# First block entered with undivided rows, and one weight remainder moved ahead of a rotation

### Which function is being tuned?

```python
for i in range(DEPTH):                                   # first block
    h = rmsnorm(x, ln1_g[i]) @ w_in[i]                   # IN_COLS columns: fq fk fv ff dq dk dv c_q c_kv k_r
    (fq, fk, fv, ff, dq, dk, dv, c_q, c_kv, k_r) = jnp.split(h, split_points, axis=-1)
    ...                                                  # three kinds of attention, w_o, residual
    x = x + (jax.nn.silu(g) * u) @ w_down[i]
...
def hybrid_mixer(xn, w_in, ret_g, hgrn_g, w_out, lb):    # second block
    proj = xn @ w_in                                     # 18 blocks of 256 columns here
    q = rotary(to_heads_2(rq, RET_HEADS), pos)
    k = rotary(to_heads_2(rk, RET_HEADS), pos) * (RET_HEAD_DIM ** -0.5)
    ...                                                  # retention and HGRN2 scans, w_out
```

### Which lines change?

Three things move.

1. In the first block TensorE turns the raw rows, and the split out of PSUM follows with the gain alone. The squares, the power and a table of roots by column are made later, behind the first products; each result is multiplied by the root when it leaves PSUM (by a table for tiles whose columns are tokens, by a per-row scale for the others). Some of the copies out of PSUM change between ACT and DVE.
2. The two latent products take all first-by-first parts ahead, then first by rest, then rest by first; the load of the gate columns is issued earlier; the filler products ahead of the first block's products are partly replaced.
3. In the mixers the remainder of the last item stands ahead of the third rotation, and ACT issues the last two exchanges one item earlier.

```diff
+FIRST_BANK = [(0, 1, 2, 3), (6, 7, 2, 3)]
+ENTRY_BY_DVE = [(0, 1), (4, 5)]
...
# ScalarE
+            act.dma_start(wf, w["w_in"][0].rearrange("(k p) n -> p k n", p=P)[:, :, 768:772]).then_inc(wu_loaded, 16)
             act.wait_ge(s_small, SMALL)
-            squares(act, BY_ROWS, None, sumsq)
...
                 if lay:
-                    squares(act, BY_HALVES, lambda i: (x_out, past(x_out) - 3 + i), sumsq)
-                scale_last_tokens(act, past, 0)
+                    act.dma_start(wf, w["w_in"][lay].rearrange("(k p) n -> p k n", p=P)[:, :, 768:772]).then_inc(wu_loaded, 16)
+                else:
+                    split_round(act, past, 0)
                 act.wait_ge(s_par, 2 * (lay + 1))
-                act.dma_start(wf, w["w_in"][lay].rearrange("(k p) n -> p k n", p=P)[:, :, 768:772]).then_inc(wu_loaded, 16)
-                if lay == 0:
-                    split_round(act, past, 0)
-                turn_split_act(act, past, 0, 0, par[:, C_LN1:C_LN1 + 8])
+                turn_split_act(act, past, 0, 0, par[:, C_LN1:C_LN1 + 8], FIRST_BANK[lay], ENTRY_BY_DVE[lay])
...
                 last.then_inc(rounded, 1)
+                if lay:
+                    squares(act, BY_HALVES, lambda i: (x_out, past(x_out) - 3 + i), sumsq)
+                else:
+                    squares(act, BY_ROWS, None, sumsq)
+                    for dst, src in lambda_rows():
+                        act.dma_start(dst, src).then_inc(s_lamr, 16)
+                split_round(act, past, 2)
...
+                    if (lay, j) == (0, FF_STEPS - 1):
+                        split_round(act, before(lay + 1), 0)
...
-                    if i in (15, 16):
-                        exchange_halves(i - 13)
+                    if i in (14, 15):
+                        exchange_halves(i - 12)
# VectorE
-                norm_dve(dve, past, 0)
...
-                turn_split_dve(dve, past, 0, 0, par[:, C_LN1:C_LN1 + 8],
-                               (lambda: split_rest(dve, past, 0)) if lay == 0 else None)
+                gain, banks, by_dve = par[:, C_LN1:C_LN1 + 8], FIRST_BANK[lay], ENTRY_BY_DVE[lay]
+                for k in range(KD):
+                    if k == (0, 2)[lay]:
+                        for i in by_dve:
+                            split_first_dve(dve, past, 0, gain, i, banks)
+                    if k == 2 and lay == 0:
+                        split_rest(dve, past, 0)
+                    split_rest_dve(dve, past, 0, gain, k, banks, by_dve)
                 split_rest(dve, past, 1)
...
+                mean_squares_dve(dve, past, 0)
+                nc.vector.tensor_copy(root_rows, rs.unsqueeze(2).broadcast_to([P, TT, P])).then_inc(root_table, 1)
                 split_rest(dve, past, 2)
+                dve.wait_ge(root_table, past(root_table) + 2)
+                nc.vector.tensor_copy(root_cols, psum[:, 1, 0:S]).then_inc(root_table, 1)
...
-                    if BEFORE_LEVELS + it < N_IN2 and (it or not lay):
+                    if BEFORE_LEVELS + it < N_IN2 - 1 and (it or not lay):
                         rest_of_weights(BEFORE_LEVELS + it)
+                    if it == LEVELS:
+                        rest_of_weights(N_IN2 - 1)
                     if (lay, it) == (0, 10):
                         normalise_first_rows(BY_ROWS[2:])
                     if it >= 7:
                         rotate(it - 7)
# TensorE
-            idle_products(3, IDLE_PRODUCTS["first rows"])
+            for b in range(4):
+                turn_bank(b, X, FIRST_BANK[0][b]).then_inc(turned, 1)
...
                 if lay:
-                    idle_products(7, IDLE_PRODUCTS["first block"])
-                turn_normed(pe, past, 0, 0)
+                    for b in range(4):
+                        pe.wait_ge(x_out, past(x_out) - (2 if b < 2 else 0))
+                        turn_bank(b, X, FIRST_BANK[lay][b]).then_inc(turned, 1)
...
                 for i in range(2):
                     latents(i)
+                pe.wait_ge(root_table, past(root_table) + 1)
+                for t in range(TT):
+                    last = nc.tensor.transpose(psum[:, 1, t * P:(t + 1) * P], root_rows[:, t, :], ident)
+                last.then_inc(root_table, 1)
```

More of the change, by code:

```diff
@@ L50 @@
              ("fq", 0, 256), ("fk", 256, 256)]
-IN_OWNER = ["dve", "dve", "act", "dve", "act", "act", "dve", "act", "dve", "act", "dve"]
+IN_OWNER = ["dve", "dve", "dve", "dve", "act", "dve", "dve", "act", "act", "dve", "dve"]
 IN_COUNT = [IN_OWNER[:i + 1].count(IN_OWNER[i]) for i in range(len(IN_BLOCKS))]
@@ L268 @@
     "mla_weights_loaded": (80, 0, 0), "sums_of_squares": (16, 16, 0), "mean_squares": (2, 2, 0),
-    "rms_ready": (2, 2, 0), "first_tokens_normalised": (2, 0, 0), "last_tokens_normalised": (2, 4, 0),
-    "root_rows_then_table": (2, 3, 0),
+    "rms_ready": (2, 2, 0), "last_tokens_normalised": (0, 4, 0),
+    "root_rows_then_table": (5, 3, 0),
     "up_products_scaled": (22, 0, 0), "turned_in_psum": (13, 13, 0), "turned_first_parts_by_dve": (4, 0, 0), "turned_first_parts_by_act": (12, 1, 0),
@@ L724, in squares @@
                                      accum_out=ss[:, t, at + 1:at + 2]).then_inc(done, quarters(chunks[n:n + 1]))
[L726 to L730, removed]
         def mean_squares_dve(dve, past, n, parts=0):
@@ L735, in mean_squares_dve @@
             dve.wait_ge(rms, past(rms) + n + 1)
[L737 to L741, removed]
         def norm_pool(pool, past, n):
@@ L745, in norm_pool @@
             pool.tensor_tensor(rs, rs, expo[:, 0:TT], ALU.pow).then_inc(rms, 1)
[L747 to L753, removed]
         def turn_bank(b, rows=None, bank=None):
@@ L850, in turn_mixed_rest, with turn_split_act @@
                                     XT1[:, 2 * b:2 * b + 2, :].bitcast(F32), ALU.subtract).then_inc(xt_rest, 1)
[L852 to L859, removed]
+        def turn_split_act(act, past, n, nth, gain, banks=(0, 1, 2, 3), by_dve=(0, 1)):
+            for k in range(KD):
+                if k not in by_dve:
+                    act.wait_ge(turned, past(turned) + 4 * n + k // 2 + 1)
+                    nc.scalar.activation(XT1[:, k, :], psum[:, banks[k // 2], (k % 2) * S:(k % 2 + 1) * S], ACT.Copy,
+                                         scale=gain[:, k:k + 1]).then_inc(xt1_act, 1)
@@ new lines, in split_first_dve, with split_rest_dve @@
+        def split_first_dve(dve, past, n, gain, k, banks):
+            dve.wait_ge(turned, past(turned) + 4 * n + k // 2 + 1)
+            nc.vector.tensor_scalar(XT1[:, k, :], psum[:, banks[k // 2], (k % 2) * S:(k % 2 + 1) * S], gain[:, k:k + 1], None,
+                                    ALU.mult).then_inc(xt1_dve, 1)
+        def split_rest_dve(dve, past, nth, gain, k, banks, by_dve):
+            if k in by_dve:
+                dve.wait_ge(xt1_dve, past(xt1_dve) + 2 * nth + by_dve.index(k) + 1)
+            else:
+                dve.wait_ge(xt1_act, past(xt1_act) + 6 * nth + (k | 1) + 1 - sum(i < k for i in by_dve))
+            nc.vector.scalar_tensor_tensor(out=XT2[:, k, :], in0=psum[:, banks[k // 2], (k % 2) * S:(k % 2 + 1) * S],
+                                           scalar=gain[:, k:k + 1], in1=XT1[:, k, :].bitcast(F32),
+                                           op0=ALU.mult, op1=ALU.subtract).then_inc(xt_rest, 1)
@@ L860, in turn_split_dve @@
+        def turn_split_dve(dve, past, n, nth, gain):
             for k in range(2):
-                nc.vector.tensor_scalar(XT1[:, k, :], psum[:, 0, k * S:(k + 1) * S], gain[:, k:k + 1], None,
-                                        ALU.mult).then_inc(xt1_dve, 1)
+                split_first_dve(dve, past, n, gain, k, (0, 1, 2, 3))
             for k in range(KD):
[L864 to L872, removed]
+                split_rest_dve(dve, past, nth, gain, k, (0, 1, 2, 3), (0, 1))
         def over(v):
@@ L1210, in exchange_rope, with copied_by_act @@
                         act.dma_start(dst[a:a + half], src[b:b + half]).then_inc(done, 16)
-                def copied_by_act(i, dst, k):
+                def copied_by_act(i, dst):
                     act.wait_ge(proj, past(proj) + projected_with(i))
-                    nc.scalar.activation(dst, block_out(i).rearrange("p (a b) -> p a b", a=2), ACT.Copy,
-                                         scale=k).then_inc(free_act, 1)
-                split_round(act, past, 2)
+                    for t in range(TT):
+                        last = nc.scalar.activation(dst[:, t], block_out(i)[:, t * S:(t + 1) * S], ACT.Copy, scale=rs[:, t:t + 1])
+                    last.then_inc(free_act, 1)
+                act.wait_ge(rms, past(rms) + 1)
                 act.wait_ge(proj, past(proj) + 2)
@@ L1221, in _ @@
                         act.wait_ge(lat_sq, past(lat_sq) + t)
-                    nc.scalar.activation(junk, block_out(t)[:, 0:Q_RANK], ACT.Square,
+                    nc.scalar.activation(junk, block_out(t)[:, 0:Q_RANK], ACT.Square, scale=rs[:, t:t + 1],
```

(112 more changed lines are left out.)

10 lines of the change are left out of this document (3 added, 7 removed).

### What did one profiled run look like?

The page is one execution under the profiler, slowest core; times in us unless marked ns, Lnnn a source line. Parts: engine busy times, 40 slices in busy tenths (PEclk is TensorE's granted clock), DMA queues, the critical chain, the costliest instruction groups (busy, mean ns, idle before and its releaser), DMA issues.

```text
span 1888.2 us, 25915 instructions
## 1 busy us (share of the span) xinstructions
PE 1477.6 (78%) x11064; PEld 1108.9 (59%) x11064; DVE 789.1 (42%) x1239; ACT 577.9 (31%) x910; POOL 59.9 (3%) x56
## 2 busy tenths in 40 slices
PE   8999999999999999896545455479999654545546
PEld 7999999899999899882211112149988211111212
DVE  4667777656777798640100101019964010010101
ACT  4556554465555575330000000017532000000001
POOL 0010000001000000100000000002010000000000
PEclk9999999999999999998877778789999886777868
DMA  9317555442665294599999999998469999999997
GB/s 309 125 48 251 178 188 183 131 140 78 224 201 179 82 293 158 209 364 431 431 428 430 429 431 428 430 400 265 145 227 358 429 431 428 431 428 431 429 430 317
DMA packets 173672, 563.20 MB, mean 298 GB/s; under 512 B 12592, under 2 KB 132902, under 8 KB 145782
## 3 DMA queue, kind: packets, MB, share of 16 engines
q1 hardware_dynamic: 163510, 551.49, 75.0%
q10 hardware_dynamic: 10048, 10.05, 1.8%
HBM read 558.04 MB, written 1.05 MB: 296 GB/s over the span
## 4 chain that ended last, share of the span: by engine, by line
PE 44%; issue 23%; DMA 19%; PEld 7%; DVE 5%; ACT 2%; POOL 0%; ACTq 0%; SPq 0%; POOLq 0%; DVEq 0%; PEldq 0%
PE psum L2644 8%; PE psum L2892 5%; DMA ring<-in_w_down 4%; DMA arena<-in_w_gate 4%; DMA ring<-in_w_up 3%; PE psum L2614 3%; PE psum L2591 2%; PE psum L2593 2%; PE psum L2592 2%; PE psum L2747 2%; PE psum L2509 2%; PE psum L2874 2%; PEld psum L2614 2%; DMA arena<-in_w_up 2%; DMA ring<-in_w_in 2%
## 5 line engine op out<-in xcount | busy, mean ns | idle before, releaser
L2892 PE MATMUL psum<-ring,arena 128*32 128x512 f32 (+1 forms) x1600 | 280.2, 693 | 202.3 <-DMA ring<-in_w_down 78.3
L2892 PE MATMUL psum<-arena 128*32 128x512 f32 x1024 | 204.9, 696 | 146.2 <-DMA ring<-in_w_up 40.6
L2892 PEld LDWEIGHTS psum<-ring,arena 128*32 128x32 f32 x1600 | 70.5, 128 | 351.6 <-issue 349.0
L921 DVE TENSOR_TENSOR W<-ring,W 128x2048 fp32r<-128x2048 f32 (+1 forms) x92 | 206.4, 2243 | 113.9 <-ACT W L902 113.6
L2240 DVE TENSOR_TENSOR arena<-arena,psum 128x512 f32<-128x512 f32 x16 | 11.0, 689 | 455.3 <-PE psum L2892 455.3
L2591 PE MATMUL psum<-XT,W 128*128 128x256 f32 x704 | 199.9, 284 | 0.2
L2593 PE MATMUL psum<-XT,W 128*128 128x256 f32 x704 | 199.1, 283 | 0.0
L2592 PE MATMUL psum<-XT,W 128*128 128x256 f32 x704 | 199.0, 283 | 0.0
L902 ACT ACTIVATE W<-ring 128x2048 fp32r<-128x2048 f32 (+1 forms) x92 | 172.2, 1872 | 77.2 <-PE psum L2593 42.8
L2892 PEld LDWEIGHTS psum<-arena 128*32 128x32 f32 x1024 | 49.9, 126 | 246.2 <-issue 246.2
L2644 PE MATMUL psum<-rounded_slot,rounded_slot 128*128 128x256 f32 x1216 | 180.2, 289 | 7.8 <-DVE rounded_slot L804 7.8
(11 more groups left out here) (329 smaller groups left out, 2554.9 us busy)
## 6 DMA issues: line engine op xcount, KB each, us to landing
ring<-in_w_down SPq DMA_DIRECT2D x36, 2048.0 KB, 29.5
ring<-in_w_up SPq DMA_DIRECT2D x32, 2048.0 KB, 30.6
ring<-in_w_up SPq DMA_DIRECT2D x58, 1024.0 KB, 5.2
ring<-in_w_gate SPq DMA_DIRECT2D x28, 2048.0 KB, 33.2
ring<-in_w_in SPq DMA_DIRECT2D x54, 1024.0 KB, 7.3
arena<-in_w_up SPq DMA_DIRECT2D x24, 2048.0 KB, 33.0
arena<-in_w_down SPq DMA_DIRECT2D x20, 2048.0 KB, 30.1
arena<-in_w_gate SPq DMA_DIRECT2D x20, 2048.0 KB, 29.8
```

What stands on the lines that cost most here:

```text
L921: nc.vector.tensor_tensor(W2[split_pair(v)][:, c], slot(v % SLOTS_1)[:, c], W1[split_pair(v)][:, c].bitcast(F32), ALU.subtract).then_inc(r ...
L2892: last = nc.tensor.matmul(psum[CAP * e:CAP * (e + 1), b, 0:cols.stop - cols.start], src[:, 4 * half + k, CAP * e:CAP * (e + 1)], tiles[e][ ...
```

### What were the times without the change?

| what | value |
| --- | --- |
| median of 3 runs (lowest, highest) | 1893.28 us (1888.13, 1896.19) |
| the profiled execution: its time, its span | 1889.97 us, 1888.2 us |
| PE busy | 1477.6 us (78%) |
| DVE busy | 789.1 us (42%) |
| ACT busy | 577.9 us (31%) |
| POOL busy | 59.9 us (3%) |
| DMA | 563.20 MB, mean 298 GB/s |
| chain that ended last, by engine | PE 44%, issue 23%, DMA 19%, PEld 7%, DVE 5%, ACT 2% |

### What did the forecast say?

Where the change acts TensorE is nearly always busy, so the time it stands for other engines counts. Mixers 6.9, first layer's entry 2.1 and second layer's 3 sum to 12 us less: 1881 us, range 1873 to 1890.

### Faster or slower?

The kernel now needs 1.1% less time.

The changed kernel took 1871.78 us (median of 4 runs, 1870.81 to 1872.98) against 1893.37 us before (4 runs, 1888.13 to 1896.19): a ratio of 0.9889 with a 95% interval of 0.9867 to 0.9912, or 16.7 to 25.2 us less. The two profiled spans are 1888.2 and 1869.0 us, 19.2 us apart.

A forecast was written before the change was run, and what follows sets the result against it.

The forecast's parts named there:

- the waits of the mixers: Last item of each mixer: TensorE's stands for a weight remainder, 3.6 and 3.3 us, should both go, 6.9 us.
- First layer's entry: First block, first layer: with the gate columns' load issued earlier, the 2.1 us in which TensorE stood should go.
- the undivided rows: First layer's entry: rows turned undivided give little more, because weights still land when they did; no size given.
- Second layer's entry: Second layer's first block: DVE begins remainders some 3 us earlier; TensorE gains about 3 us, not the whole 4.4.
- Roots in the slack: Between attention units: the roots applied later fall on DVE and ACT, where they have slack; no size given.
- two or three microseconds a layer of this kind: Opposite case: root table and copies on DVE delay the blocks' remainders, expert transfers swallow the mixers' gain: 1898 us.
- Expert stretches pass the gain on: Expert stretches: bound by transfers that begin as mixer slots are released, they should start and end that much earlier.

### Why the prediction missed the size

**The main cause of the outcome.** The forecast was 12 us less, 1881 us, with a range from 1873 to 1890; measured were 1871.78 against 1893.37 us, 21.6 less. The main cause lies in the mixers: with the last weight remainder made ahead of a rotation, TensorE neither stands before the last item nor runs part of that item at half its clock. With the mixers' lines changed alone the kernel took 1881.04 us against 1891.7. Of the 19.2 us between the two profiled spans the first block gave 6.95 and the mixers 6.27 + 5.66 = 11.9, where the forecast had 6.9 for the mixers. So of the 7.2 us by which the spans beat the forecast, 5.0 lie in the mixers and 1.85 in the first block.

**The step that failed: the waits of the mixers were priced by their length.** The forecast said that TensorE stood 3.6 and 3.3 us for the last weight remainder, and that 6.9 us would go. The waits did go, by the mechanism forecast. But the item behind each wait then ran part of its way at a granted clock of 0.50, which is 1.2 of 2.4 GHz: it took 8.23 and 7.47 us before, and 5.92 us in both mixers after, at 1.00. That is 2.31 + 1.55 = 3.9 us that no row of waits shows. What shows that the stand itself did it is a run that filled the wait of the kernel before with products that nobody reads, the lists of DVE, ACT and the transfers and the end of the wait left as they were: the item took 5.99 us in both mixers at a full clock, and the time fell to 0.9988 of before (0.9979 to 0.9998). The waits and the clock make 6.9 + 3.9 = 10.8 of the 11.9 us; the rest is pieces of 0.5 us and less around the item. The size differs between executions: in two others with such a wait ahead of the first mixer's last item, 3.47 and 3.54 us, the item took 7.33 and 7.48 us, so the slow clock cost 1.4 to 2.3 us a mixer.

The Trainium skill, on the page "TensorE: Matmul & The Clock Gate", section "What's actually happening", says that "the default state is throttled, and activity releases the throttle", with 1.2 GHz idle and 2.4 GHz busy. The traces agree on the two levels: 20 products in 4.4 us at 0.50 against 40 in 4.5 us at 1.00.

**First layer's entry: the wait went, but the undivided rows gave more than nothing.** Forecast were 2.1 us, for the early load of the gate columns, and little more for the rows; the traces show 3.07 at the first block of 256 columns. The gate products started at 22.42 us before and 19.14 us after. With the load alone moved they started at 20.78 us, 1.6 earlier, and with undivided rows but a late load at 20.22 us, 2.2 earlier. The forecast that undivided rows give little more, because the weights land when they did, did not hold: in the four profiled executions with undivided rows the first rounding of weights began at 10.06 to 11.29 us, in the four with divided rows at 11.68 to 12.49, and DVE's second weight remainder ended at 18.92 us in the changed kernel instead of 19.88. In the kernel before ACT divides rows until 11.24 us and then waits for the weights until 11.74; why they also landed earlier stays open.

**Second layer's entry: the net is right, by two errors against each other.** Forecast were 3 us, because the gate columns still wait behind DVE's remainders. PE was 3.49 us ahead late in the first layer (a product at 312.11 us before and 308.62 after) and 7.38 us at the second layer's gate products (345.32 and 337.95), so the entry itself gave 3.9. By the second block of 256 columns 0.9 of that was gone, most of it in a stand of 0.60 us for DVE's remainder of that block's weights, which the kernel before does not have. What is left is 6.49 - 3.49 = 3.0 us, which meets the forecast by luck.

**Roots in the slack: right but for that stand.** In DVE's list the copy of the root table stands ahead of that remainder, which ended 6.44 us after the first block of 256 columns began, instead of 5.69; that this copy is the cause is read from the list and shown by no run. The forecast had feared two or three microseconds a layer of this kind. Otherwise no delay by the added scaling was found; the attention stretches even gave 0.4 and 0.5 us, and PE's waits for ACT's copies of the turned probabilities fell from 3.6 to 2.8 us. That copies moved from ACT to DVE did this is argued, not shown.

**Expert stretches pass the gain on: right.** PE is 13.2 us ahead when it enters the first of them and 13.5 us ahead near its end, so the transfers swallowed nothing.

**What stays open.** With the entries of the first block alone changed the kernel took 1879.84 us (median) against 1891.7, 9.6 to 15.9 us less, where traces show 7. The profiled execution from which the forecast took its rows was one of the quicker ones: 1889.97 us, with 11 of the kernel's 32 other runs below it and all of them between 1886.23 and 1896.19. Two ways in which others are longer were seen in another execution with the same entries. Ahead of the first layer's gate products the load came 1.2 us later, TensorE stood 3.15 us instead of 2.08, the clock fell to 0.58, and PE was 2.75 us behind at the second layer's entry. There a stand of 2.00 us, no longer than before, was followed by 0.62, and another 0.9 us were lost. The changed kernel shortens the first stand to 0.69 us and has, in place of the second, one of 1.46 us ahead of the gate products; of the four profiled executions with the old entry of the second layer one shows that slow stretch, of the four with the new one none. With the load alone moved the kernel gained 1.3 to 4.9 us, which fits the first way but does not settle its size; no run changes the second layer's entry alone. How often either happens, and whether they are all of the surplus, stays open.

### What carries over to other kernels?

Price a wait of TensorE with the products behind it: read the granted clock and the count of products in the stretch after the wait, since a PE that is 100% busy may be at half its speed. Where such a wait comes from an engine whose list holds an item for TensorE behind another that waits for a transfer, put the item ahead; where it can't go, products that nobody reads can hold the clock. And before a forecast rests on one profiled execution, see where it lies among the runs, and read more than one where TensorE stands: the same wait was followed by a full clock in one execution and by a slow one in another.

### What did the runs show of the hardware that was not expected?

- The length of a stand alone did not tell whether the clock fell behind it. Ahead of the first layer's gate products a stand of 2.08 us left the clock at 1.00, and one of 3.15 us in another execution was followed by 0.58; there a load 1.2 us later cost 2.75 us. At the second layer's entry a stand of 2.01 us left it at 1.00, and one of 2.00 us in that other execution was followed by 0.62. In the mixers 3.59 us were followed by 0.50 and 2.31 us by 0.66.
- A load of 16 KB, issued at 11.23 us behind five small broadcast loads, ended ACT's wait at 21.75 us, and at 22.96 us in another execution; with rows undivided and those five behind it, issued at 11.02 us, it did so at 19.55 us in one execution. Which of the two did it is not shown.
